# One step of a hybrid decoder trunk: the SSM in chunks of 16 as full-height Toeplitz matmuls over u carried through DRAM, and near half of B's table made by GpSimd

## The chip, the cores and the metric

One Trainium2 chip, all 8 cores (NeuronCores), each with its own eighth of the batch: one prompt sequence of 2048 positions and 16 sample sequences of 8 positions, 2176 rows of 1024 channels. No core talks to another. The metric is the device time of the slowest core in microseconds (us), the median over runs. TensorE multiplies matrices into PSUM (8 banks of 128 x 512 fp32), VectorE, ScalarE and GpSimd work element by element, SyncE (SP) issues transfers; GpSimd issues the transfers of the weights.

## The reference, cut to what matters

```python
xn = rms_norm(x, norm_mix)
b_g, c_g, xc, u = split(xn @ w_in)                  # 512 channels each
conv_out = b_g * causal_conv3(c_g * xc)
# S5 group: 32 groups of 16 channels, 64 complex states each
lam_bar = exp((lam_re + 1j*lam_im) * exp(log_dt))
b_bar = ((lam_bar - 1) / lam)[..., None] * b
h_t = lam_bar * h_{t-1} + b_bar @ u_t
y_t = Re(c @ h_t) + d * u_t
z = gelu(y);  ssm_out = z * sigmoid(z @ w_glu + b_glu)
x = x + concat(conv_out, ssm_out) @ w_out
x = x + (silu(hn @ w_gate) * (hn @ w_up)) @ w_down  # hn = rms_norm(x)
y = rms_norm(x)
```

The last conv rows and the last SSM states are outputs too.

## The kernel before

The rows stand in an order that makes chunks of 8 positions cheap: column s*272+c of every transposed tensor is position s of chunk c (256 prompt chunks, then 16 sample sequences, each one chunk). Tensors are cut in five column parts q of 436 (the last 432).

**Stages.** (1) XN: per 128-row tile t, ScalarE squares x (`sq`, L488), VectorE takes a reciprocal and multiplies x by it and by the norm weight (`xn0`, L793, with a scalar_tensor_tensor at L801 that reads XR and G1B from SBUF), TensorE transposes (`tr`, L259), ScalarE and VectorE cast to XT (`xt`). After 4, 7, 11 and 14 tiles a part of the u projection follows (`proj`, L281). (2) Tables: B's table (state response of a chunk's end to each input position), K's table (Toeplitz kernel over 8 positions), CH (response of each position to the incoming state). VectorE makes B's products PB and their sums TB in full (six operations 128x2048 at L759), TensorE transposes them (`b_table`, L335), ScalarE casts them to BLT. CLR and CLI (C times powers of lambda, six operations 128x2304) feed `k_table` (L350); ScalarE spreads KTS into KT with zeros between groups; GpSimd makes CH from CLR and CLI (L1183, L1185), whose end is the signal CHP("last"). (3) Four blocks j of 128 channels: conv projections `cx(j, q)` (C times x, L294), their product `vx` on VectorE, `halo` and `tap` on ScalarE (L563, L571), two more `taps` on VectorE (L850), B projections `bm` (L298) and `mix` (L841). SSM: `e_prompt` (L303, 64 matmuls with 32 contraction rows per block) gives each chunk's end contribution, `scan_part` (L861) turns it by COS and SIN, scans 256 chunks in 4 x 2 scans of 256 per half block, turns back and writes Z and ZPO; `y_out` (L365) adds 36 Toeplitz matmuls of 128x128x272 (KT times UB at an offset) and 64 narrow ones (CH times Z) per block; `gelu` (L593) writes MIX. `e_sample` (L319) gives the sample states. (4) `glu`, `w_out`, the second norm, gate and up (L421), down (L435), final norm.

**Order.** Every engine's list is written out by hand and runs in order; a wait for a semaphore stands in front of the instruction that needs it, and everything behind it on that engine waits too. PSUM banks go round in rings (`eight` early and late, `four` for projections and outputs, banks 4 to 7 for the scans). A ring's next user waits for the previous holder's reader (`BK.turn`). GpSimd's list holds the weight loads too: `load_win(n)` (L1117) for n of 6 and more waits for the last projection of the weight block that held its buffer.

Of the kernel before, what the change touches and what calls it, by code (L numbers as in the profile page):

```python
# [80 lines left out]
def program(counts, known):  # L81
# [20 lines left out]
    x1_s = nc.dram_tensor("x1_s", [NPOS, D], F32, kind="Internal").ap()  # L102

    with ExitStack() as st, nc.allow_non_contiguous_dma(reason="small param layouts"):
# [21 lines left out]
        ZR = [T("Z%d" % i, 125184 + i * 4352, [128, 2, 4, NC_], BF16) for i in range(2)]
        IDF = T("IDF", 123904, [128, 2, 128])
        G1B = T("G1B", 125184, [128, D])
        KTS = T("KTS", 129536, [128, 512])
        BDR = T("BDR", 67584, [128, 16, 32])  # L130
        NBDI = T("NBDI", 61472 + 2048, [128, 16, 32])
        COS = [T("COS%d" % i, 133888 + i * 8192, [128, 4, NCP]) for i in range(2)]
        SIN = [T("SIN%d" % i, 133888 + i * 8192 + 4096, [128, 4, NCP]) for i in range(2)]
        S1 = T("S1", 150272, [128, 2, 2, NCP])
        S2 = T("S2", 150272 + 4096, [128, 2, 2, NCP])
        S3 = T("S3", 150272 + 8192, [128, 2, 2, NCP])
        PARP = T("PARP", 152320, [128, NPB - NPT])
        WIN = [T("WIN%d" % i, 162560 + i * 2048, [128, 8, 128], BF16) for i in range(NWI)]
        WGLU = T("WGLU", 162560, [128, 4, 512], BF16)
        KT = T("KT", 174848, [128, 4, 8, 128], BF16)  # L140
        CH = T("CH", 183040, [128, 16, 8, 2, 32], BF16)
# [5 lines left out]
        PB = [T("PB%d" % i, o, [128, 8, 16, 16]) for i, o in enumerate((133888, 142080, 87040, 95232))]
        TB = [T("TB%d" % i, o, [128, 4112], BF16) for i, o in enumerate((53248, 183040))]
        CLR = T("CLR", 34816, [128, 16, 9, 16])
        CLI = T("CLI", 34816 + 9216, [128, 16, 9, 16])  # L150
        CLP = T("CLP", 143104, [128, 16, 9, 16])
        q_off = [61472]
        m_off = [199424]

        def qt(name, n=256):
            t = T(name, q_off[0], [128, n])
            q_off[0] += n * 4
            return t
# [1225 lines left out]
```

## Time and profile before

| | us |
|---|---|
| median of 3 runs | 809.97 |
| lowest and highest run | 808.4 and 853.06 |
| profiled execution, span of its slowest core (core 0) | 806.1 |
| spans of the eight cores | 800.7 to 806.1 |
| granted TensorE clock, mean | 0.988 |

A row of a profile names the line of the kernel, the engine, the operation and the tile written and read, then partitions x elements. Durations come from the profiled execution; engine times that overlap don't add up to the span. The page's 40 slices show TensorE near full from 100 us on, and VectorE near full up to 220 us.

### The profile page before, as it was taken

How to read it: one execution, taken by the hardware profiler on the slowest of the kernel's cores; microseconds unless marked ns; L12 is line 12 of the kernel's file. 1: busy time of each engine (PE TensorE's matmuls, PEld its weight loads, DVE VectorE, ACT ScalarE, POOL GpSimd, SP SyncE). 2: the span in 40 equal slices, each digit the busy share in tenths (PEclk: the TensorE clock that was granted, in tenths of full speed). 3: DMA queues.
4: the chain of work that ended last, by engine and by line, in shares of the span. 5: the costliest groups of instructions: out<-in, count | busy, mean ns of one | idle time of the engine just before them, and what ended most of it. 6: DMA issues, size and time to landing. Idle time of an engine off the chain costs nothing.

```text
span 806.1 us, 13070 instructions; the slowest of 8 cores (800.7 to 806.1 us)
## 1 busy us (share of the span) xinstructions
PE 752.6 (93%) x4853; PEld 393.5 (49%) x4876; DVE 373.4 (46%) x543; ACT 256.2 (32%) x488; POOL 63.0 (8%) x97
## 2 busy tenths in 40 slices
PE   1678899999799999999999999999999999999996
PEld 0345555555354555555555555555555444444442
DVE  3779899999935887112222212222221122323332
ACT  6686473454145555111111111111111121111111
POOL 3004060002000001010100100101000000000000
PEclk9998999999799999999999999999999999999999
DMA  8930204115345886242242332422420233333221
GB/s 209 309 83 7 48 4 65 17 24 83 78 106 225 277 244 165 49 76 43 41 78 39 55 64 40 71 48 40 79 40 1 105 105 104 105 105 105 104 99 60
DMA packets 24397, 72.51 MB, mean 90 GB/s; under 512 B 2832, under 2 KB 3856, under 8 KB 24336
## 3 DMA queue, kind: packets, MB, share of 16 engines
q0 software_dynamic: 10368, 24.12, 18.1%
q1 hardware_dynamic: 13680, 47.34, 17.5%
q8 instruction: 41, 0.67, 0.3%
q10 hardware_dynamic: 288, 0.21, 0.1%
q14 instruction: 20, 0.16, 0.1%
HBM read 77.60 MB, written 18.17 MB: 119 GB/s over the span
## 4 chain that ended last, share of the span: by engine, by line
PE 88%; DVE 4%; issue 3%; DMA 2%; ACT 2%; SPq 1%; DVEq 0%; ACTq 0%
PE PSUM L421 40%; PE PSUM L435 20%; PE PSUM L290 13%; PE PSUM L406 7%; DMA XR<-x 2%; PE PSUM L377 2%; PE PSUM L395 2%; PE PSUM L270 1%; PE PSUM L382 1%; PE PSUM L312 1%; DVE S L888 1%; ACT XT L506 1%; ACT JNK L489 1%; PE PSUM L345 1%; DVE XN L801 0%
## 5 line engine op out<-in xcount | busy, mean ns | idle before, releaser
L421 PE MATMUL PSUM<-XT,WGU 128*128 128x436 bf16 (+1 forms) x1760 | 324.0, 347 | 0.0
L421 PEld LDWEIGHTS PSUM<-XT,WGU 128*128 128x128 bf16 x1760 | 171.9, 98 | 151.0
L936 DVE TENSOR_TENSOR ACT<-PSUM,SIL 128x436 bf16<-128x436 f32 (+1 forms) x110 | 67.2, 611 | 252.5 <-PE PSUM L421 252.0
L435 PE MATMUL PSUM<-WD,ACT 128*128 128x512 bf16 x733 | 160.7, 379 | 2.0 <-DVE ACT L936 1.2
L740 ACT ACTIVATE SIL<-PSUM 128x436 f32<-128x436 f32 (+1 forms) x110 | 58.7, 534 | 258.8 <-PE PSUM L421 258.8
L290 PE MATMUL PSUM<-XT,WIN 128*128 128x436 bf16 (+1 forms) x640 | 125.0, 356 | 4.8 <-DVE XT L815 2.7
L435 PEld LDWEIGHTS PSUM<-WD,ACT 128*128 128x128 bf16 x748 | 73.1, 98 | 89.4 <-issue 1.4
L290 PEld LDWEIGHTS PSUM<-XT,WIN 128*128 128x128 bf16 x640 | 62.8, 100 | 62.8 <-issue 12.8
L1108 DVE TENSOR_TENSOR X1R<-PSUM,X1R 128x512 f32<-128x512 f32 x34 | 23.5, 691 | 84.5 <-PE PSUM L435 84.5
L489 ACT ACTIVATE JNK<-X1R 128x1024 bf16<-128x1024 f32 x17 | 18.0, 1057 | 138.4 <-DVE X1R L1108 138.4
L406 PE MATMUL PSUM<-WOUT,MIX 128*128 128x512 bf16 x264 | 60.4, 379 | 0.4
L270 PE MATMUL PSUM<-IDB,XN 128*128 128x128 bf16 x272 | 22.0, 234 | 29.9 <-DVE XN L801 28.3
L406 PEld LDWEIGHTS PSUM<-WOUT,MIX 128*128 128x128 bf16 x272 | 26.1, 98 | 29.0
L1127 POOL DMA_DIRECT2D WGU<-wgu x22 | 11.7, 530 | 358.4 <-PE PSUM L421 255.8
L270 PEld LDWEIGHTS PSUM<-IDB,XN 128*128 128x128 bf16 x272 | 18.8, 105 | 35.5 <-issue 31.3
L1086 DVE TENSOR_TENSOR X<-PSUM,X 128x512 f32<-128x512 f32 x34 | 23.3, 687 | 12.1 <-PE PSUM L406 12.1
L489 ACT ACTIVATE XN<-X 128x1024 bf16<-128x1024 f32 x17 | 18.0, 1057 | 33.0 <-DVE X L1086 33.0
L377 PE MATMUL PSUM<-UB,KT 128*128 128x272 bf16 x144 | 23.9, 296 | 3.8 <-DVE ZPO L907 3.3
L791 DVE RECIPROCAL RS<-RS 128x1 f32<-128x1 f32 (+1 forms) x43 | 6.8, 159 | 37.4 <-ACT RS L494 37.4
L506 ACT CAST XT<-PSUM 128x512 bf16<-128x512 f32 x43 | 23.0, 588 | 1.9 <-PE PSUM L270 1.8
L1113 DVE SCALAR_TENSOR_TENSOR YO<-X1R,RS,G3B 128x1024 f32<-128x1024 f32 x17 | 21.8, 1284 | 2.7 <-DVE RS L791 2.4
L807 DVE SCALAR_TENSOR_TENSOR XN<-X,RS,G2B 128x1024 bf16<-128x1024 f32 x17 | 21.8, 1284 | 2.1 <-DVE RS L791 0.5
(132 smaller groups left out, 522.3 us busy)
## 6 DMA issues: line engine op xcount, KB each, us to landing
WGU<-wgu POOLq DMA_DIRECT2D x22, 512.0 KB, 5.1
XR<-x SPq DMA_DIRECT2D x17, 512.0 KB, 17.0
X<-x SPq DMA_DIRECT2D x17, 512.0 KB, 5.9
x_s<-X SPq DMA_DIRECT2D x17, 512.0 KB, 3.5
X1R<-x_s SPq DMA_DIRECT2D x17, 512.0 KB, 4.1
y<-YO SPq DMA_DIRECT2D x17, 512.0 KB, 2.9
WD<-wd POOLq DMA_DIRECT2D x22, 256.0 KB, 5.9
WIN<-win POOLq DMA_DIRECT2D x16, 256.0 KB, 4.5
```

The costliest lines, as they stand in the source:

```text
L270: mm = e.matmul(PSUM[:, b, kk * 128:(kk + 1) * 128], lhsT=XN[i][:, k * 128:(k + 1) * 128], rhs=IDB[:, :], start=True, stop=True)
L290: mm = e.matmul(PSUM[:, b, 0:hi - lo], lhsT=WIN[i][:, k, :], rhs=XT[:, k, lo:hi], start=(k == 0), stop=(k == 7))
L377: e.matmul(PSUM[:, b, 0:NC_], lhsT=KT[:, j, tau, :], rhs=UB[j][:, (s - tau) * NC_:(s - tau + 1) * NC_], start=(tau == 0), stop=False, skip ...
L406: mm = e.matmul(PSUM[:, b, :], lhsT=MIX[k][:, t * 128:(t + 1) * 128], rhs=WOUT[k][:, half * 512:(half + 1) * 512], start=(k == 0), stop=(k ...
L421: mm = e.matmul(PSUM[:, b, 0:hi - lo], lhsT=WGU[f % 3][:, gi, k, :], rhs=XT[:, k, lo:hi], start=(k == 0), stop=(k == 7))
L435: mm = e.matmul(PSUM[:, b, :], lhsT=ACT_[f][:, t * 128:(t + 1) * 128], rhs=WD[f][:, half * 512:(half + 1) * 512], start=(f == 0), stop=(f ...
L489: e.activation(out=junk, in_=x, func=AF.Square, accum_out=SS[ci][:, t:t + 1]).then_inc(SQ.sem, SQ.up((ci, t)))
L506: e.copy(out=XT[:, hh * 4:hh * 4 + 4, t * 128:(t + 1) * 128], in_=PSUM[:, b, :].rearrange("p (k c) -> p k c", k=4)).then_inc(XTA.sem, XTA. ...
L740: e.activation(out=SIL[n % 2][:, 0:hi - lo], in_=PSUM[:, b, 0:hi - lo], func=AF.Silu).then_inc(SLA.sem, SLA.up((f, q)))
L936: e.tensor_tensor(out=ACT_[f][:, lo:hi], in0=PSUM[:, b, 0:hi - lo], in1=SIL[(5 * f + q) % 2][:, 0:hi - lo], op=MUL).then_inc(ACV.sem, ACV. ...
L1086: e.tensor_tensor(out=xs, in0=PSUM[:, b, :], in1=xs, op=ADD).then_inc(X1V.sem, X1V.up((t, half)))
L1108: e.tensor_tensor(out=xs, in0=PSUM[:, b, :], in1=xs, op=ADD).then_inc(Y1V.sem, Y1V.up((t, half)))
```

## The change

Chunks grow from 8 to 16 positions, as two halves of 8: a prompt chunk c (now 128 of them) has its first half in columns 0 to 127 of each s and its second half in columns 144 to 271, the samples are in 128 to 143. u (UB) is written to DRAM and read back as UG with (position in the half, channel in the group) on the partitions, 128 high, one slice per group of 16 channels. The Toeplitz part is then, per group, one full 128x128x272 matmul (within a half) and one of 128x128x128 (first half into second half); its matrices TT come from a table KW that goes through DRAM. The state parts contract over all 128 rows (`ends`) or over 64 (`y_out`). GELU writes back into UG; z goes through DRAM to MIX's layout before GLU. Projections use a ring of six banks, `ends` banks 6 and 7.

B's table has a near half (second half of the chunk, powers 7 to 0) that GpSimd makes from four products, a difference and a sum, and a far half that is the near one times lambda^8: GpSimd makes the product with the imaginary part (`lam8`), VectorE the rest (`far_half`). C's far half (`far_c`), the copies of samples (`samples`), ZPO (`last_state`) and part of ZN go to GpSimd too.

The core of the diff ("..." where lines are left out):

```diff
@@ tensor
+            def b_table(h, ri, ring):
+                e.wait_ge(*(PP(("tb", ri)) if h else TEV(ri)))
...
+            def k_table():
+                e.wait_ge(*PP("bd"))
+                e.wait_ge(*PV("cli"))
+                bb = [next(six) for _ in range(3)]
...
+            def ends(j):
...
+                e.wait_ge(*LDU[j](0))
...
+                for ri in range(2):
+                    for k in range(4):
+                        for h, lo in ((1, NH1), (0, 0)):
+                            for g in range(2):
+                                ps = slice(64 * g, 64 * g + 64)
+                                mm = e.matmul(PSUM[ps, 6 + ri, k * NCP:(k + 1) * NCP], lhsT=BLT[:, h, ri, 4 * j + k, ps],
+                                              rhs=UG[j][:, 2 * k + g, lo:lo + NCP], ...
+            def y_out(j, k):
...
+                    if j == 0:
+                        e.wait_ge(*LDT(7))
+                        e.wait_ge(*CHP("last"))
...
+                    e.matmul(PSUM[:, b, 0:NC_], lhsT=TT[:, ga, 0:128], rhs=UG[j][:, gl, :], ...
+                    e.matmul(PSUM[:, b, NH1:NC_], lhsT=TT[:, ga, 128:256], rhs=UG[j][:, gl, 0:NCP], ...
+                for h, lo, n in ((0, 0, NH1), (1, NH1, NCP)):
                     for ri in range(2):
+                        for g, b in enumerate(bb):
+                            ps = slice(64 * g, 64 * g + 64)
+                            mm = e.matmul(PSUM[:, b, lo:lo + n], lhsT=CHT[ps, h, ri, 4 * j + k, :],
+                                          rhs=z[ps, ri, k, 0:n], ...
@@ tensor's order (the order before: e_prompt(i+1) in cx(i+1), then bm(i), y_out(i), block by block)
+            cx(0, 0); cx(0, 1); b_table(0, 0, six); k_table(); cx(0, 2); b_table(0, 1, six); cx(0, 3); cx(0, 4)
+            ends(0); cx(1, 0..4); ends(1); cx(2, 0..4); bm(0, 0); ends(2); bm(0, 1); y_out(0, 0); ...; y_out(0, 3)
+            cx(3, q) with y_out(1, q - 1); ends(3); bm(1, q) with y_out(2, q - 1)
+            ends_sample(six); y_out(3, 0..3); bm(2, 0..4); bm(3, 0..4); glu
@@ scalar
+            xc(1, 4)
+            angles(2)
+            tap(0)
+            xc(2, 0)
+            halo(1)
...
             def tap(j):
                 if j == 0:
-                    e.wait_ge(*BTP((3, 3)))
-                    e.wait_ge(*KTM("kt"))
+                    e.wait_ge(*CHP("last"))
...
+            sines(2)
+            sines(3)
+            for k in range(4):
+                gelu(0, k)
+            tap(1)
@@ vector
+            def far_half(ri):
...
+                for a in range(16):
+                    if a % 4 == 0:
+                        e.wait_ge(*TEP((ri, a // 4)))
+                    e.scalar_tensor_tensor(out=TBH[0][ri][:, a, :], in0=row(x)[:, a, :], scalar=LPR[:, a, 8:9],
+                                           in1=row(t)[:, a, :], op0=MUL, op1=op).then_inc(...
...
-            tt(f4(PB[0]), l8q(L9R), b8(bbr), MUL, "pb0", "bbi")
             xn0(6)
-            tt(f4(PB[1]), l8q(L9I), b8(bbi), MUL, "pb1")
             xn0(8)
             xt(0, 5)
-            tt(tbo(0), pbo(0), pbo(1), SUB, "tb0", "pb1")
             xn0(10)
             xt(0, 7)
-            tt(f4(PB[3]), l8q(L9I), b8(bbr), MUL, "pb3")
...
+            e.wait_ge(*TEP((1, 3)))
+            tt(f4(CLR), ch8(O_CR), lam_c(LPR), MUL, "clr0")
+            far_half(0)
+            tt(f4(CLI), ch8(O_CR), lam_c(LPI), MUL, "cli0")
+            vx(0, 0)
+            far_half(1)
+            vx(0, 1)
+            e.wait_ge(*TEV(1))
+            tt(f4(CLP), ch8(O_CI), lam_c(LPI), MUL, "clp")
             tt(f4(CLR), f4(CLR), f4(CLP), SUB, "clr", "clp")
+            tt(f4(CLP), ch8(O_CI), lam_c(LPR), MUL, "clq", "clr")
             tt(f4(CLI), f4(CLI), f4(CLP), ADD, "cli", "clq")
...
+            for i in range(3):
+                scan_part(i, 0)
+                vx(i + 1, 0)
+                scan_part(i, 1)
+                scan_part(i, 2)
+                vx(i + 1, 1)
+                scan_part(i, 3)
+                vx(i + 1, 2)
+                scan_part(i, 4)
+                vx(i + 1, 3)
+                vx(i + 1, 4)
+                if i == 1:
...
+                    for q in range(5):
+                        mix(0, q)
+                if i < 2:
+                    taps(i, 1)
+                    taps(i, 0)
+            for part in range(5):
+                scan_part(3, part)
+                mix(1, part)
+            taps(2, 1)
+            taps(2, 0)
...
+            for q in range(5):
+                mix(2, q)
             taps(3, 1)
             taps(3, 0)
@@ gpsimd
+            def prod(o, lam, b, key):
+                e.tensor_tensor(out=f4(PB[o]), in0=lam_b(lam), in1=bh8(b), op=MUL).then_inc(PP.sem, PP.up(key))
...
+            e.wait_ge(*PV("bbi"))
+            prod(0, LPR, bbr, "pb0")
+            prod(1, LPI, bbi, "pb1")
+            e.wait_ge(*PP("pb1"))
+            e.tensor_tensor(out=f4(PB[0]), in0=f4(PB[0]), in1=f4(PB[1]), op=SUB).then_inc(PP.sem, PP.up("tb0"))
+            prod(2, LPR, bbi, "pb2")
             e.wait_ge(*LDX[6](("x", 16)))
             load_win(4)
             load_win(5)
+            prod(3, LPI, bbr, "pb3")
+            e.wait_ge(*PP("pb3"))
+            e.tensor_tensor(out=f4(PB[2]), in0=f4(PB[2]), in1=f4(PB[3]), op=ADD).then_inc(PP.sem, PP.up("tb1"))
...
+            e.wait_ge(*XNV((0, 13)))
...
+            for ri in range(2):
+                for q in range(4):
+                    lam8((PB[1], PB[3])[ri], LPI, 4 * q, (PB[2], PB[0])[ri], (ri, q))
...
+            load_win(10)
+            load_win(11)
+            for j in range(4):
+                e.wait_ge(*STU[j](1))
+            far_c(0)
+            samples(0)
+            far_c(1)
+            samples(1)
+            last_state(0)
+            far_c(2)
+            load_win(12)
+            load_win(13)
+            far_c(3)
...
+            def lam8(out, t, a, x, key):
+                e.tensor_tensor(out=row(out)[:, a:a + 4, :], in0=row(x)[:, a:a + 4, :], in1=la8(t, a, 128),
+                                op=MUL).then_inc(TEP.sem, TEP.up(key))
+            def far_c(q):
...
+                e.tensor_tensor(out=t0, in0=cr, in1=lr, op=MUL).then_inc(CHP.sem, CHP.up(("a", q)))
+                e.tensor_tensor(out=t1, in0=ci, in1=li, op=MUL).then_inc(CHP.sem, CHP.up(("b", q)))
+                e.wait_ge(*CHP(("b", q)))
+                e.tensor_tensor(out=CHT[:, 1, 0, rows, :], in0=t0, in1=t1, op=SUB).then_inc(CHP.sem, CHP.up(("r", q)))
...
@@ sync
+            def load_z(j):
+                e.wait_ge(*STZ[j](0))
...
+                if j == 2:
+                    e.wait_ge(*MXV((2, 4)))
+                for g in range(8):
+                    e.dma_start(out=MIX[4 + j][16 * g:16 * g + 16, :].rearrange("p (s c) -> p s c", s=8),
+                                in_=zld(j, g)).then_inc(LDZ[j].sem, LDZ[j].up(g, 16))
```

TensorE's order is written here in short form. GLU waits for all four loads of z.

## Rows read from the trace of the kernel before

**Rows 1.** The page: busy time, share of the span and instructions of each engine

```profile
PE 752.6 (93%) x4853; PEld 393.5 (49%) x4876; DVE 373.4 (46%) x543; ACT 256.2 (32%) x488; POOL 63.0 (8%) x97
```

**Rows 2.** Busy time by stretch: stretch, length, each engine, granted clock, DMA

```profile
60.00:80.00 20.00, 16.55 (x114) 9.88 (x115) 19.62 (x14) 13.23 (x24) 9.06 (x9) 0.83 0.03 2
160.00:180.00 20.00, 20.00 (x168) 10.30 (x167) 19.01 (x31) 11.01 (x23) 0.53 (x1) 1.00 0.21 32
200.00:220.00 20.00, 13.84 (x370) 7.09 (x369) 18.37 (x36) 4.84 (x13) 0.80 (x2) 0.75 0.40 91
```

**Rows 3.** TensorE's timeline: start, duration, line, operation, count, idle before

```profile
42.16 6.05 PE L290 MATMUL PSUM<-XT,WIN 128*128 128x436 bf16 x32 [1.35 <-ACT XT L506]
...
75.34 6.00 PE L290 MATMUL PSUM<-XT,WIN 128*128 128x432 bf16 x32
...
86.67 0.45 PE L360 MATMUL PSUM<-CLR,BDR 128*32 128x128 f32 x8
...
224.16 7.53 PE L290 MATMUL PSUM<-XT,WIN 128*128 128x436 bf16 x40
231.53 14.87 PE L395 MATMUL PSUM<-MIX,WGLU 128*128 128x436 bf16 x80
```

**Rows 4.** TensorE's groups by line: busy time, mean ns, idle before

```profile
L377 PE MATMUL PSUM<-UB,KT 128*128 128x272 bf16 x144 | 23.9, 296 | 3.8 <-DVE ZPO L907 3.3 <-ACT MIX L599 0.5
...
L382 PE MATMUL PSUM<-Z,CH 128*32 128x272 bf16 x256 | 14.2, 302 | 0.0
L345 PE MATMUL PSUM<-IDH,TB 128*128 128x128 bf16 x128 | 8.3, 219 | 2.6 <-DVE VX L838 2.5
L312 PE MATMUL PSUM<-UB,BLT 32*128 32x256 bf16 x256 | 7.7, 268 | 0.4 <-ACT UB L518 0.4
L328 PE MATMUL PSUM<-UB,BLT 32*128 32x16 bf16 x256 | 2.4, 172 | 2.3 <-issue 2.3
```

**Rows 5.** VectorE's groups by line and shape

```profile
L857 DVE SCALAR_TENSOR_TENSOR CA<-VX,PARA,CA 128x2176 f32<-128x2176 f32 x8 | 20.7, 2586 | 0.1
L888 DVE TENSOR_TENSOR_SCAN S<-RR,S 128x256 f32<-128x256 f32 x32 | 19.4, 668 | 0.1
...
L893 DVE TENSOR_TENSOR S<-S,COS 128x1024 f32<-128x1024 f32 x8 | 9.7, 1216 | 0.2
...
L759 DVE TENSOR_TENSOR PB<-L9R,bbr 128x2048 f32<-128x2048 f32 x1 | 2.3, 2280 | 0.0
...
L759 DVE TENSOR_TENSOR p<-p,p 128x144 f32<-128x144 f32 x1 | 0.3, 308 | 0.0
```

**Rows 6.** Timeline of VectorE and GpSimd from 109 us on

```profile
109.91 1.88 POOL L1183 CAST CH<-CLR 64x2048 bf16<-64x2048 f32 x1 [0.19 <-POOL CH L1176]
...
110.33 2.02 DVE L904 TENSOR_TENSOR Z<-S,S 128x510 bf16<-128x510 f32 x1
...
111.96 2.13 POOL L1185 TENSOR_SCALAR CH<-CLI 64x2048 bf16<-64x2048 f32 x1 [0.17 <-POOL CH L1183]
112.27 1.84 DVE L907 TENSOR_TENSOR ZPO<-S,S 128x2 f32<-128x2 f32 x1
...
114.03 0.68 DVE L904 TENSOR_TENSOR Z<-S,S 128x510 bf16<-128x510 f32 x1
```

**Rows 7.** VectorE's timeline in the first stage

```profile
24.02 0.42 DVE L759 TENSOR_TENSOR bbi<-bbi,qd 128x256 f32<-128x256 f32 x1
...
27.60 2.48 DVE L801 SCALAR_TENSOR_TENSOR XN<-XR,RS,G1B 128x1024 bf16<-128x1024 f32 x2 [0.17 <-DVE RS L791]
...
41.22 0.68 DVE L815 CAST XT<-PSUM 128x512 bf16<-128x512 f32 x1
```

**Rows 8.** ScalarE's tap; issues of x (ns min, median, max); time to landing

```profile
L580 ACT ACTIVATE CA<-VX,PARA 128x2176 f32<-128x2176 f32 x4 | 8.4, 2106 | 0.0
...
L1230 SPq DMA_DIRECT2D XR<-x x17: 327/421/1388, 1.1 to 34.5; - x17
...
X<-x SPq DMA_DIRECT2D x17, 512.0 KB, 5.9
```

More of the change, by code:

```diff
@@ L126, in program @@
[L126 to L141, printed above, removed]
+            (137984, 142080, 87040, 91136, 95232, 99328, 103424, 107520))]
+        XN = [T("XN%d" % i, 73728 + 2048 * i, [128, D], BF16) for i in range(4)]
@@ L147, in program @@
[L147 to L158, printed above, removed]
+        m_off = [195328]
@@ L256, in tensor @@
             eight = cycle(range(8))
-            four = cycle(range(4))
+            six = cycle(range(6))
             def tr(ci, t):
@@ L662, in scalar @@
             ubs(3)
[L663 removed]
+            masks(1, 0)
+            masks(1, 1)
             sines(0)
             ubs(4)
[L666 to L678 removed]
@@ L714, in scalar @@
-            gelu(3)
+            xc(0, 0)
+            xc(0, 1)
+            masks(0, 0)
+            angles(1)
+            xc(0, 2)
+            masks(0, 1)
+            e.wait_ge(*LDH0(0))
+            for i in range(2):
+                z_const(i)
+                z_h0(i)
+            xc(0, 3)
+            xc(0, 4)
+            sines(1)
+            xc(1, 0)
+            e.wait_ge(*LDCC(0))
+            halo(0)
+            xc(1, 1)
+            xc(1, 2)
+            xc(1, 3)
+            xc(1, 4)
@@ L715, in scalar @@
+            tap(2)
+            for k in range(4):
+                gelu(3, k)
+            tap(3)
             for q in range(5):
@@ L1065, in vector @@
+            taps(2, 1)
+            taps(2, 0)
+            e.wait_ge(*ES("es"))
+            e.wait_ge(*PP("zn"))
+            b = BK.of["es"]
+            znf = PARP[:, 512:1024]
+            e.tensor_tensor(out=znf, in0=PSUM[:, b, :], in1=znf, op=ADD).then_inc(ZNV.sem, ZNV.up("last"))
+            for q in range(5):
+                mix(2, q)
             taps(3, 1)
@@ new lines, in gpsimd @@
+            for j in range(4):
+                e.wait_ge(*STU[j](1))
[8 more added lines that the diff above has]
+            far_c(3)
+            samples(2)
+            samples(3)
+            last_state(1)
+            e.wait_ge(*LDH0(0))
+            e.wait_ge(*CHP("last"))
+            for ri, (c0, c1, op) in enumerate(((LPR, LPI, SUB), (LPI, LPR, ADD))):
+                if ri:
+                    e.wait_ge(*PP(("zn", 0)))
+                e.tensor_tensor(out=ZN[:, ri], in0=H0[:, 0, :, :], in1=l8(c0), op=MUL).then_inc(PP.sem, PP.up(("za", ri)))
+                e.tensor_tensor(out=ZT, in0=H0[:, 1, :, :], in1=l8(c1), op=MUL).then_inc(PP.sem, PP.up(("zb", ri)))
+                e.wait_ge(*PP(("zb", ri)))
+                e.tensor_tensor(out=ZN[:, ri], in0=ZN[:, ri], in1=ZT, op=op).then_inc(
+                    PP.sem, PP.up("zn" if ri else ("zn", 0)))
@@ new lines, in gpsimd @@
+            load_win(15)
+            load_win(14)
+            last_state(2)
+            e.wait_ge(*PJ((6, 4)))
+            load_wout(4)
+            e.wait_ge(*PJ((1, 4)))
+            load_wout(5)
+            load_wout(0)
+            load_wout(1)
+            last_state(3)
+            load_wout(2)
+            load_wout(3)
+            e.wait_ge(*PJ((11, 4)))
+            e.wait_ge(*PJ((7, 4)))
+            for k in range(4):
+                e.dma_start(out=WGLU[:, k, :], in_=wglu_d[k]).then_inc(LDGLU.sem, LDGLU.up(k, 16))
```

828 lines of the change are left out of this document (403 added, 425 removed).

## The prediction, made before the change was run

> **What bounds the kernel now.** I read the busy shares first: TensorE is busy 93% of 806.1 us [rows 1]. Then the stages, as busy time by stretch [rows 2]: in 60 to 80 us TensorE has 16.6 of 20 and VectorE 19.6; in 160 to 180 us TensorE has 20.0 and VectorE 19.0, two engines full at once; in 200 to 220 us TensorE has 13.8 at a mean clock of 0.75, which is what a few waits in a row and tiny matmuls cost. Then TensorE's timeline for the milestones [rows 3]: second part of the u projection at 42.2, its last part done at 81.3, K's table at 86.7, last projection from 224.2, GLU from 231.5. What follows GLU (574.6 us up to the span's end) the change leaves alone, so everything is decided by when GLU starts. The reader should see in rows 2 that taking work from one engine alone can't help there, and that both matter only as long as nobody else holds them up.
>
> **TensorE's work.** The 144 Toeplitz matmuls (23.9 us), the 256 narrow state matmuls (14.2), B's transposes (8.3) and the sample ends (2.4, plus an idle 2.3) are read from their groups [rows 4]. A full-height pair (one block, two groups) has 2x(272+128) columns, then 8 matmuls of 144 or 128 columns in two halves of the array side by side. At the rate of the 272-column rows (the Toeplitz ones: 0.12 to 0.14 us apart) that is 0.34 + 0.24 to 0.48 us; I take 0.7, which makes 16x0.7 = 11 us in place of 38. Bound: 9 to 13. B's transposes halve (-4), sample ends -3.5, block ends 7.7 to some 4 (-4), K's table grows from one bank to just over two (2.0 to 4.6 us, +2.6). Saved: about 36 us of TensorE.
>
> **VectorE's work.** [rows 5] With 128 chunk steps for 256, each 1024-wide product (1.216 us, 32 of them) comes half as often (-19.4), the 512-wide sums too (-5.5), the sixteen Z writes of 0.68 [rows 6] too (-5.4); a scan falls from 0.668 to about 0.37 us (the 256 steps take 2x256/0.96 ns = 0.53, half of it goes), -8.5; the end states leave for GpSimd (-5.8); turns -3, the sample state -3. B's table: six 2048-wide operations (2.28 each, 13.7 us) leave, 32 scalar_tensor_tensor of 128 elements come. A 128x144 tensor_tensor takes 0.307 and the two-scalar form is a little dearer in rows 5; they overlap by some 0.07, so 0.27 each, 8.6 us (bounds 0.2 and 0.33: 6.4 to 10.6). Sum: about -56 us of the 184 between 20 and 220.
>
> **GpSimd's work, and the port.** It gets six products and sums of 128x2048, eight of 128x512 (lam8), 24 of 128x512 (far_c), six of 256, copies and BD's blocks. The trace has no two-operand operation on GpSimd. Nearest rows [rows 6]: a CAST of 2048 elements 1.88 us, a TENSOR_SCALAR 2.13 with a wait in it, 1.90 without. Low end: two operands cost as one, 1.9 us (0.5 for 512). High end: three passes (read, read, write), 6 us (1.55). I take two passes, 4.0 us and 1.05 us, because the same rows show that GpSimd and VectorE use one port in turn: VectorE's Z (0.68 alone) takes 2.02 and ends right after the CAST; a two-column tensor_tensor of 0.15 takes 1.84 and ends with the TENSOR_SCALAR; between the two, each got one instruction. An engine that has one way in will fetch two operands one after the other.
> The Trainium skill, GPSIMD Engine Reference, 3.1 "Elementwise — side-by-side cycle accounting", gives a measured 4497 ns for a tensor_tensor of 2048 fp32 elements (2293 ns on VectorE, which rows 5 bear out with 2.28): by it the sum below would be some 5 us longer, so this page speaks against moving B's table there.
>
> **First delay: XN.** Today [rows 7] the pair XN 4, 5 starts at 27.6 and takes 2.48 us, and the cast behind XN 9 at 41.2 lets the second projection part go at 42.2. XN reads two SBUF operands. GpSimd starts at 25.0 (bbi is done at 24.4, the longer power table adds 0.5). In turns: first product 25.0 to 29.0, XN4 to 30.3, second to 34.3, XN5 to 35.6, difference to 39.6, XN6 to 40.9, third product to 44.9, XN7 to 46.2, XN8 to 47.8 (GpSimd waits for x tile 16), fourth product to 51.8, XN9 to 53.1, its cast 53.7. So the second part goes at 53.8 instead of 42.2. That VectorE no longer makes PB itself helps nothing here, because it waits. Behind it the transposes, casts and squares keep their distance: the last u part ends at 92.9 (81.3 before), +11.6.
>
> **Second delay: K's table.** GpSimd's queue is in order: XN13 (69.5), four memsets 2.1, eight BD copies with waits and turns 7.5, copy 2, lam8 8x1.05 = 8.4: 89.4. Only then VectorE may start CLR (it waits for the last lam8). CLR 2.2, far_half 4.3, CLI 2.2, vx 0.5, far_half 4.3, vx 0.5, four 2048-wide at 2.3: cli at 112.5. TensorE did its first four conv projections by 98.9 and B's far half by 99.8, and waits 12.8 us (clock down to half behind it). k_table ends at 119 (6.5), two projections, the last B table, four projections: 129.
>
> **Third delay: far_c.** GpSimd's load_win(10) and (11) stand ahead of far_c and wait for the last projections of block 0: 129. From there 24x1.05, sixteen waits for semaphores of 0.17 (the gap between its two) [rows 6], two window loads, samples: 31 us alone; scan 0 on VectorE has 14 two-operand instructions in the same time, +6: CHP("last") at 166. ScalarE's tap(0) waits for it, xc(2,0) and everything of ScalarE stands behind tap(0); VectorE's taps(0) waits for tap(0), and scan 1 and vx(2,0) stand behind that. TensorE has six banks: three pairs of block 2 (to 156), then it stands.
>
> **The rest, a chain through VectorE.** tap 2.1, two taps 5.0 [rows 8, 5], products 2.4, vx: vx(2,0) at 177. Scan 1 with the other vx and two turns 12.5: 189.5. mix(0,4) waits for its projection, which waits for banks that gelu(0) frees only after four sines: 198.6. tap(1), taps(1) 8: 206.7. Scan 2 with vx(3) 13.4, TensorE's last pair and ends(3) 3.6: 223.7. Scan 3 with mix(1) 13.4: 237. tap(2) 2.1, taps(2) 5: 244.2. bm(2) starts here, 7.5 (40 matmuls in 7.53) [rows 3], at half clock in part +1.7, mix 0.6: 254. taps(3) 5: 259.1. bm(3) 7.5: GLU at 266.6, +35.1 against 231.5.
> **DRAM trips** I cost at nothing: u is stored by 98 and needed at 129; K's rows have from 121 to 188; z of block 3 needs mix(2,4) (254), then 16 issues of 0.42 and 5.9 to land [rows 8], 266.6, just under bm(3). Without that cover, each us counts in full.
> **Sum.** 806.1 + 35.1 = 841.2 for the profiled execution. The median of the runs, 809.97, lies 3.9 above its span: 845.
>
> **Rivals.** (A) GpSimd's two operands cost as one. Then XN is not held (VectorE's lighter list pays for it), lam8 is done at 72.5, cli 95.6, block 0 at 111, CHP("last") 132, and the same chain of 101 us ends at 233: +2, 812. For: 1.9 us for one operand. Against: one shared port. (B) The other side, faster: the stalls after K's table do not bind and TensorE alone does, deciding if CHP("last") comes before TensorE reaches block 2 (before 126 with cli at 96). Then 96 + 5 (k_table) + 56 projections of 1.49 (83) + B, ends, outputs, samples 17 + the wait for taps(3) 5.6 = 207: -24, 786. For: rows 2, both engines are relieved by 36 and 56 us. Against: far_c is 24 operations after block 0 in any case. (C) As forecast, and the small rows of z (544 B) land late: two loads of 8 pieces at twice the time, +10 to +15: 857. (D) The arbitration lets VectorE pass more often than in turns: -8 early, -5 at far_c, some -5 more: 827; that lies inside the forecast's own range, 822 to 862.
>
> **How the numbers follow.** Forecast with D 0.57, C 0.10, A 0.20, B 0.13. A measurement here tells about 2% (16 us) from no change: 793.8 to 826.2 is "same". Faster: B, 0.12. Same: A and a little of D, 0.23. Slower: 0.65. Range: the high end is GpSimd between two and three passes (+26 by three) or C, 866; the low end takes in A, 804.
>
> **What would show it.** Right: XN starts several us apart between 27 and 53 with XN durations of 3 to 5 us; GpSimd two-operand 2048 near 4 us; second u part near 54; K's table near 112 with TensorE idle ahead of it at half clock; ScalarE's CA activation waiting on GpSimd until near 166; TensorE idle 20 us in block 2; two idle times, ahead of bm(2) and bm(3). Wrong: GpSimd products near 2 us, XN at 1.28, TensorE without a gap of 10 us between 90 and 180. Most exposed is the price of GpSimd's operation, then the chain after CHP("last"), which I worked out in order by hand.

## The result, and the profile after

The changed kernel is slower: 5.55% over the kernel before (ratio 1.0555, 95% interval 1.0536 to 1.0574), a median of 854.94 us where 845.0 was forecast. The ratio leaves out executions in which a whole die was clearly slowed at a lower granted clock; of those that are left, one of two in e2, one of five in e9, one of four in e10 and seven of nine in e12 still have two to four cores at 0.93 to 0.96 that take some us longer, and why e12 has so many is open. The profiled execution has a span of 851.9 us on its slowest core, core 4. First the page of that core, busy time and share:

```profile
PE 746.9 (88%) x4412; PEld 388.1 (46%) x4412; DVE 352.9 (41%) x510; ACT 239.1 (28%) x484; POOL 134.1 (16%) x158
```

Against [rows 1] TensorE and VectorE have less to do, GpSimd twice as much, and the span grew by 45.8. So the time is idle time. The windows (length, each engine's busy time, granted clock, DMA) answer to [rows 2]:

```profile
20.00:40.00 20.00, 8.13 (x40) 4.52 (x41) 19.55 (x15) 10.08 (x21) 15.72 (x4) 1.00 0.86 267
60.00:80.00 20.00, 15.11 (x130) 9.55 (x129) 9.97 (x14) 16.59 (x37) 8.50 (x12) 1.00 0.00 1
160.00:180.00 20.00, 10.61 (x49) 4.86 (x47) 4.57 (x3) 3.97 (x9) 12.75 (x14) 0.83 0.16 27
...
240.00:276.00 36.00, 23.54 (x128) 11.31 (x127) 15.98 (x15) 6.62 (x10) 4.79 (x10) 0.76 1.02 198
```

In 160 to 180 us both engines were full; now TensorE has 10.6 of 20, VectorE 4.6, and GpSimd 12.8: two fast engines wait for the slow one. In 20 to 40 us VectorE is busy all the time and TensorE hardly, which means that VectorE's instructions have become long. Its timeline says which:

```profile
24.23 9.60 DVE L838 SCALAR_TENSOR_TENSOR XN<-XR,RS,G1B 128x1024 bf16<-128x1024 f32 x2 [0.17 <-DVE RS L828]
...
34.68 9.38 DVE L838 SCALAR_TENSOR_TENSOR XN<-XR,RS,G1B 128x1024 bf16<-128x1024 f32 x2 [0.17 <-DVE RS L828]
...
44.31 10.79 DVE L838 SCALAR_TENSOR_TENSOR XN<-XR,RS,G1B 128x1024 bf16<-128x1024 f32 x2 [0.17 <-DVE RS L828]
```

Two XN took 2.48 us before [rows 7], 9.4 to 10.8 now. Beside them runs GpSimd, whose products of 2048 take 3.84 us alone and 4.82 in turns:

```profile
24.14 3.84 POOL L1192 TENSOR_TENSOR PB<-LPR,bbr 128x2048 f32<-128x2048 f32 x1 [13.35 <-DVE bbi L796]
27.94 4.82 POOL L1192 TENSOR_TENSOR PB<-LPI,bbi 128x2048 f32<-128x2048 f32 x1
32.90 5.30 POOL L1198 TENSOR_TENSOR PB<-PB,PB 128x2048 f32<-128x2048 f32 x1
```

TensorE's timeline from there to the GLU (start, duration, idle before and what ended it) answers to [rows 3], where the second u part began at 42.16 and the GLU at 231.53:

```profile
55.96 8.03 PE L300 MATMUL PSUM<-XT,WIN 128*128 128x436 bf16 x32 [11.03 <-DVE XT L852]
...
115.94 0.68 PE L341 MATMUL PSUM<-CLR,BD 128*32 128x128 f32 x8 [13.79 <-DVE CLI L796]
...
175.90 3.06 PE L300 MATMUL PSUM<-XT,WIN 128*128 128x436 bf16 x8 [8.36 <-ACT XC L597]
183.46 7.53 PE L300 MATMUL PSUM<-XT,WIN 128*128 128x436 bf16 x32 [4.49 <-DVE VX L900]
...
248.16 0.39 PE L393 MATMUL PSUM<-UG,TT 128*128 128x272 bf16 x1 [6.37 <-DVE PARP L1076]
...
266.10 10.23 PE L300 MATMUL PSUM<-XT,WIN 128*128 128x436 bf16 x40 [6.09 <-DVE CA L920]
```

Six stops, and the last line shows what a stop also costs: the 40 matmuls of a projection take 7.53 us at full clock, 10.23 after 6.09 us of idleness (the mean clock of 240 to 276 us is 0.76). The GLU begins at 276.16 us on this core. ScalarE's row ahead of the stops at 175.90 and 183.46 names who held block 2: `tap(0)` waited for far_c's last write.

```profile
173.24 2.11 ACT L618 ACTIVATE CA<-VX,PARA 128x2176 f32<-128x2176 f32 x1 [14.41 <-POOL CHT L1168]
```

Everything behind the GLU takes 575.7 us, 574.6 before. So the GLU's start is the measure of all that follows. It differs from core to core by up to 8 us; over the eight cores its mean is 229.2 us before and 273.1 after, +43.9.

### The profile page after: what moved, and what is told of

It is laid out like the page before. It is cut to its first block, busy times and chain, and to the rows that moved or that the text cites. A ratio compares the mean times of both kernels' runs of the same rounds, so it can differ in the third digit from the quotient of the medians.

```text
span 851.9 us, 12255 instructions; the slowest of 8 cores (843.7 to 851.9 us)
## 1 busy us (share of the span) xinstructions
PE 746.9 (88%) x4412; PEld 388.1 (46%) x4412; DVE 352.9 (41%) x510; ACT 239.1 (28%) x484; POOL 134.1 (16%) x158
## 4 chain that ended last, share of the span: by engine, by line
PE 78%; DVE 9%; issue 4%; POOL 4%; ACT 2%; DMA 2%; SPq 1%; DVEq 0%; ACTq 0%; POOLq 0%
PE PSUM L440 38%; PE PSUM L454 19%; PE PSUM L300 9%; PE PSUM L425 7%; DMA XR<-x 2%; PE PSUM L414 2%; DVE CA L920 1%; DVE XN L838 1%; DVE S L946 1%; PE PSUM L280 1%; DVE TB L871 1%; PE PSUM L341 1%; ACT JNK L529 1%; POOL PB L1151 1%; ACT CA L618 1%
## 5 line engine op out<-in xcount | busy, mean ns | idle before, releaser
L300 PE MATMUL PSUM<-XT,WIN 128*128 128x436 bf16 (+1 forms) x640 | 138.9, 379 | 40.8 <-DVE XT L852 15.6
L777 ACT ACTIVATE SIL<-PSUM 128x436 f32<-128x436 f32 (+1 forms) x110 | 58.6, 532 | 259.0 <-PE PSUM L440 258.9
L300 PEld LDWEIGHTS PSUM<-XT,WIN 128*128 128x128 bf16 x640 | 65.1, 105 | 107.2 <-issue 60.7
L454 PEld LDWEIGHTS PSUM<-WD,ACT 128*128 128x128 bf16 x748 | 73.1, 98 | 89.5 <-issue 1.4
L838 DVE SCALAR_TENSOR_TENSOR XN<-XR,RS,G1B 128x1024 bf16<-128x1024 f32 x17 | 44.0, 2625 | 1.5 <-DVE RS L828 1.2
L920 DVE SCALAR_TENSOR_TENSOR CA<-VX,PARA,CA 128x2176 f32<-128x2176 f32 x8 | 19.9, 2483 | 20.9 <-ACT CA L618 20.5
L597 ACT COPY XC<-PSUM 128x436 f32<-128x436 f32 (+1 forms) x20 | 10.4, 522 | 60.7 <-PE PSUM L300 35.4
```

The lines of the kernel that those rows point to most:

```text
L300: mm = e.matmul(PSUM[:, b, 0:hi - lo], lhsT=WIN[i][:, k, :], rhs=XT[:, k, lo:hi], start=(k == 0), stop=(k == 7))
L454: mm = e.matmul(PSUM[:, b, :], lhsT=ACT_[f][:, t * 128:(t + 1) * 128], rhs=WD[f][:, half * 512:(half + 1) * 512], start=(f == 0), stop=(f ...
L777: e.activation(out=SIL[n % 2][:, 0:hi - lo], in_=PSUM[:, b, 0:hi - lo], func=AF.Silu).then_inc(SLA.sem, SLA.up((f, q)))
L838: e.scalar_tensor_tensor(out=XN[u % 4][:, :], in0=XR[u % 10][:, :], scalar=RS[0][:, u:u + 1], in1=G1B[:, :], op0=MUL, op1=MUL).then_inc(XN ...
L920: e.scalar_tensor_tensor(out=caf[j], in0=vf[:, k * NC_:k * NC_ + 8 * NC_], scalar=PARA[:, A_CW + 3 * j + k:A_CW + 3 * j + k + 1], in1=caf[ ...
```

## The experiments

Each kernel is the changed one with the edit shown. "GLU" is the mean start over eight cores; the ratio is to the kernel before on the same chip (807 to 810 us).

| run | ratio | 95% interval | GLU, us |
|---|---|---|---|
| after | 1.0555 | 1.0536 to 1.0574 | 273.1 |
| e1_g1_psum | 1.0356 | 1.0334 to 1.0379 | 259.0 |
| e2_near_vector | 1.0414 | 1.0361 to 1.0466 | 260.9 |
| e3_farc_first | 1.0409 | 1.0393 to 1.0426 | 262.3 |
| e4_tap_free | 1.0502 | 1.0479 to 1.0524 | 267.7 |
| e5_es_first | 1.0567 | 1.0550 to 1.0583 | 273.6 |
| e6_es_taps3 | 1.0558 | 1.0537 to 1.0579 | 272.1 |
| e8_c_first | 1.0492 | 1.0476 to 1.0508 | 268.2 |
| e7_all | 1.0136 | 1.0114 to 1.0159 | 240.0 |
| e9_all_z_free | 1.0188 | 1.0163 to 1.0214 | 240.5 |
| e10_z_alone | 1.0610 | 1.0577 to 1.0642 | 271.8 |
| e11_near_vector_all | 1.0197 | 1.0178 to 1.0215 | 241.9 |
| e12_weights_last | 1.0080 | 1.0052 to 1.0108 | 227.2 |
| e13_weights_last_after | 1.0455 | 1.0439 to 1.0470 | 261.7 |

**The port.** e1_g1_psum:

```
+ (ScalarE) e.copy(out=PSUM[:, 6:8, :], in_=G1B[:, :])
- in1=G1B[:, :]
+ in1=PSUM[:, 6:8, :]        # XN's vector; transposes and u projection on banks 0 to 5
```

> The changed kernel, but the gain vector of XN's products is copied once by ScalarE to two PSUM banks and read from there, so that XN reads one SBUF operand and one PSUM operand instead of two SBUF operands; the transposes and the u projection use six banks instead of eight. GpSimd's six products run on as they are. Theory (GpSimd's two-operand work holds XN through the SBUF port that they share): XN's mean falls from 2.6 us to 1.3 to 1.5 us, the second u part ends at 44 to 47 us instead of 56.0, the last at 82 to 86 instead of 93. What follows waits for GpSimd's own chain (lam8 until 92, then cli), so only a part of it reaches the GLU: 2 to 6 us less, 849 to 853 us against 854.9. Rival 1 (XN is slow for another reason, its operands' rows or late x tiles): XN stays at 2.6 us and the second u part at 56. Rival 2 (six banks hold TensorE): the u parts end later than 56 and 93 us although XN is fast.

Measured: GLU 14.1 us earlier, 2% of the time, where 2 to 6 were expected. GpSimd's timeline (first two lines) and VectorE's (last two) in the same stretch:

```profile
26.48 3.84 POOL L1195 TENSOR_TENSOR PB<-LPR,bbr 128x2048 f32<-128x2048 f32 x1 [14.15 <-DVE bbi L799]
30.29 3.84 POOL L1195 TENSOR_TENSOR PB<-LPI,bbi 128x2048 f32<-128x2048 f32 x1
```
```profile
26.58 2.47 DVE L841 SCALAR_TENSOR_TENSOR XN<-XR,RS,PSUM 128x1024 bf16<-128x1024 f32 x2 [0.17 <-DVE RS L831]
...
29.90 2.47 DVE L841 SCALAR_TENSOR_TENSOR XN<-XR,RS,PSUM 128x1024 bf16<-128x1024 f32 x2 [0.17 <-DVE RS L831]
```

Both engines work side by side at the speed that each has alone, though GpSimd's list is the same. GpSimd's products are shorter too (3.84 for 4.82 us). What counts is that its memsets no longer wait until 73.2 us for XN 13 but start at 60.0, and that the copies into BD behind them meet no XN: `lam8` ended at 77.0 us instead of 92.3 and `cli` at 100.5 instead of 115.7. The expectation had kept GpSimd's chain fixed; it was held by XN as much as XN by it. The Trainium skill has the rule in SBUF — State Buffer, "Who interferes with whom": outside its 2-port modes an instruction of VectorE with at most one SBUF input stays out of GpSimd's way, one with two collides with a GpSimd instruction that reads SBUF. The trace agrees, 1.28 us against 4.8. Rival 1 and rival 2 fall (the second u part starts at 41.1 us and the last is done at 78.4).

e2_near_vector puts the near half's six operations back on VectorE (`prod` and the two sums leave GpSimd, four `tt(f4(PB[..]), ...)` products and two sums stand between the XN calls).

> One part of the change undone: the near half's four products, one difference and one sum of 2048 go back to VectorE, between the XN products where the kernel before had them; GpSimd keeps the casts, b8, BD, lam8 and far_c. Theory (shared port plus the lam8 chain behind GpSimd's six operations): XN back to 1.3 us, second u part at 46 to 50 us, lam8 done at 78 to 84 us instead of 92.3, K's table at 103 to 110 instead of 115.9, GLU 10 to 16 us earlier, 839 to 845 us. It stays slower than before, since far_c still holds tap(0) and the end of the SSM stalls. Rival (the move to GpSimd is harmless, VectorE is the bound of the early stage): VectorE's 13 us more push the table of C back, GLU not earlier than 276, 855 us or more.

GLU 12.2 us earlier; `lam8` done at 77.0, `cli` at 100.4, as in e1. The ratio has a wide interval, and e1's lies at its low end. The six cores of the profiled execution whose granted clock was 0.96 or more begin the GLU at 258.5 us in the mean, e1's eight at 259.0: the two can't be told apart. VectorE's 13 us more cost nothing at this point, so the rival falls: it was not short of time there, it was waiting. Two remedies with the same effect and only the port in common settle the first delay.

**far_c and tap(0).** e3_farc_first changes GpSimd's order: `far_c(0), samples(0), far_c(1), samples(1), load_win(10), load_win(11), far_c(2), far_c(3), last_state(0), load_win(12), load_win(13)`.

> GpSimd's order alone: far_c(0), samples(0), far_c(1), samples(1) before the weight loads 10 and 11, then far_c(2), far_c(3), and only then last_state(0) and loads 12 and 13. Theory (far_c is late because it stands behind loads that wait for TensorE's block 0, and holds tap(0) and so vx(2,0)): far_c starts at 118 to 121 us instead of 138, its last at 151 to 157 instead of 173.1, vx(2,0) at 167 to 172 instead of 182.7, GLU 10 to 14 us earlier, 841 to 845 us. Rival (VectorE itself is the bound there, tap(0) was only the last of several waits): far_c is 18 us earlier and GLU less than 4 us earlier.

far_c ends at 156.4 us, and ScalarE's row of `tap(0)` has no wait in front of it:

```profile
160.82 1.28 ACT L580 ACTIVATE SIN<-PARA,F 128x128 f32<-128x128 f32 x4
162.00 2.09 ACT L618 ACTIVATE CA<-VX,PARA 128x2176 f32<-128x2176 f32 x1
```

`vx(2,0)` at 171.4, GLU 10.8 us earlier: as the theory has it. The order of two weight loads cost a quarter of the 43.9 us.

e4_tap_free leaves the order and takes the buffer away:

```
- CT = [T("CT%d" % i, 52224 + 8192 * i, [128, 16, 8, 16]) ...]     # reaches into CA[0]
+ CT = [T("CT%d" % i, 52224 + 2048 * i, [128, 4, 128]) ...]        # far_c waits for ("i", q - 1)
- (tap(0)) e.wait_ge(*CHP("last"))
+ (tap(0)) e.wait_ge(*STU[2](1)); e.wait_ge(*STU[3](1))
```

> far_c's scratch is cut to 4 rows and moved out of the buffer of the convolution sums, so tap(0) waits for the stores of u alone and not for far_c's last; far_c stays as late as it is. Theory: tap(0) runs at 155 to 162 us, vx(2,0) at 165 to 172 instead of 182.7 though far_c still ends at 172 to 176, GLU 9 to 14 us earlier, 841 to 846 us: the wait was false sharing of a buffer. Rival (far_c's end binds through y_out(0) and mix(0,0), which still wait for it): GLU less than 4 us earlier.

GLU 5.4 us earlier, half of the expectation. `tap(0)` ran at 160.3 and `vx(2,0)` at 170.6 us, as expected, but two of far_c's products beside taps(0) took 3.04 and 3.23 us for 1.05, then VectorE's scan ran beside far_c, which now ended only at 179.9. VectorE's timeline:

```profile
174.04 7.23 DVE L947 TENSOR_TENSOR_SCAN S<-RR,S 128x128 f32<-128x128 f32 x8
181.20 0.58 DVE L901 TENSOR_TENSOR VX<-PSUM,XC 128x436 f32<-128x436 f32 x1
```

Eight scans take 2.63 us elsewhere, 7.23 here. The wait for the buffer was false, but it had also kept the two engines out of each other's way; freeing it bought some of the time back as contention. `vx`, which reads PSUM, keeps its 0.58.

**K's table.** e8_c_first: the products into CLR and CLI and far_half(0) go ahead of the wait for the last `lam8`, CLP moves to PB[0]'s room, far_half(1) goes behind `cli`.

> VectorE's order in front of K's table, and CLP in another place: the first two products of C run in the 12 us in which VectorE waited for lam8, and the far half's second sixteen operations come behind cli. Theory (K's table waits for a chain of VectorE that starts only when lam8 is done): cli ends at 105 to 109 us instead of 115.7 even if lam8 is held up some us by VectorE, K's table starts 7 to 10 us earlier, GLU 4 to 9 us earlier, 846 to 851 us. Rival (the products and lam8 take the port from each other by turns, so the idle 12 us can't be used): lam8 ends 4 us or more later than 92.3, cli not before 112, GLU less than 3 us earlier.

`cli` at 110.8, K's table 4.8 us earlier, GLU 4.9. Between theory and rival: the twelve idle us are only half usable. CLR and CLI held GpSimd's copies, `lam8` ended 6 us later (98.3), and far_half(0) in turns with it took 9.74 us for 4.29.

**The end of the SSM.** e5_es_first puts the wait for ES and the addition into `znf` ahead of `taps(2, 1)`; e6_es_taps3 also puts both `taps(3, ·)` ahead of `mix(2, 0..4)`.

> Only the addition that reads the bank of ends_sample is moved, on VectorE, from behind taps(2) to ahead of it. Theory (y_out(3,2) stands 6.4 us for that bank, a wait the prediction did not have; bm(2) stands for taps(2) as well): TensorE's idle time at 242 us goes, bm(2) starts at 248 to 249 us instead of 250.5, GLU 2 to 5 us earlier, 850 to 853 us against 854.9. Rival (taps(2) alone sets bm(2), the bank is covered by it): GLU 0 to 1 us earlier.

> As the last, and taps(3) ahead of mix(2,0..4) on VectorE, so that bm(3) needs not wait for mix(2). It tells whether z's way through DRAM is covered: load_z(2) waits for mix(2,4), whose end moves from 260.8 to about 260 to 262, while bm(3) would end at 256 to 262 instead of 276. Theory of the prediction's rival C (z's loads land late): GLU stands idle behind the loads of z and begins at 272 to 276 us, no or little gain over the last run; 848 to 853 us. If z's rows are quicker than that: GLU at 262 to 268 us, 841 to 847 us.

No gain in either that the runs can tell. TensorE's timeline of e5 on its slowest core shows the bank's stall gone (y_out(3) goes through, 0.79 us from block to block), then a wait for taps(2) in its place, and a new one ahead of the GLU:

```profile
243.16 0.28 PE L393 MATMUL PSUM<-UG,TT 128*128 128x272 bf16 x1 [0.23 <-issue]
...
243.94 0.29 PE L393 MATMUL PSUM<-UG,TT 128*128 128x272 bf16 x1
...
251.05 9.18 PE L300 MATMUL PSUM<-XT,WIN 128*128 128x436 bf16 x40 [4.15 <-DVE CA L920]
266.28 10.08 PE L300 MATMUL PSUM<-XT,WIN 128*128 128x436 bf16 x40 [6.05 <-DVE CA L920]
279.16 6.05 PE L414 MATMUL PSUM<-MIX,WGLU 128*128 128x436 bf16 x32 [2.79 <-DMA MIX<-z_s]
```

The bank was not free of cost, though. In the changed kernel `taps(2)` ends at 247.4 us, but behind it stand the addition and two blocks of y_out(3), and `bm(2)` starts at 250.5; in e5 it starts 0.35 us behind `taps(2)`. Counted from the end of ends(3), so that the cores can be compared, `bm(2)` starts after 20.0 to 20.1 us on every core of e5 and after 22.7 to 22.8 on every core of the changed kernel: 2.7 us for the bank. Of these z took back 0.3 to 3.0 us on each of the eight cores, where only two had waited for it before. The rest, some 1 us, is less than the cores differ in when they reach ends(3).

In e6 bm(2) and bm(3) run through to 268.5 us, and the GLU begins at 277.6 all the same:

```profile
277.58 7.63 PE L414 MATMUL PSUM<-MIX,WGLU 128*128 128x436 bf16 x25 [9.04 <-DMA MIX<-z_s]
```

The eight cores stood 7.8 to 10.4 us. The z trip that the forecast had costed at nothing lies right under the compute.

**All together.** e7_all is e1, e3, e4, e5 and e8.

> Five edits together: XN's vector in PSUM, far_c ahead of the loads, tap(0) freed, the ends_sample addition ahead of taps(2), C's products first. Single gains at the GLU by the runs so far: 15 us for XN's vector, 10 for far_c's place (freeing tap(0) gave 4 alone and is nearly the same wait), 3 to 8 for C's products and 2 to 5 for the bank. Theory (separate delays in one chain, which add up): GLU at 240 to 248 us, 818 to 827 us, still slower than before. Rival (one chain on VectorE binds behind all of them, so that they overlap): GLU at 252 us or later, 831 us or more.

1.0136, GLU at 240.0: the delays add up. The five ratios lie 4.5 points under the changed kernel's in sum (0.0199 + 0.0146 + 0.0053 - 0.0012 + 0.0063 = 0.0449), the five together 4.2.

e9_all_z_free adds a rewired end (main lines; TensorE's order is bm(2,0), the sample ends, bm(2,1), then y_out(3,k) and bm(2,k+2) in turn):

```
- CA = [T("CA0", 60928, ...)] * 3 + [T("CA3", 103424, ...)]
+ CA = [T("CA0", 60928, ...)] * 2 + [T("CA2", 43520, ...), T("CA3", 103424, ...)]
+ (ScalarE) tap(2) behind halo(2), tap(3) ahead of gelu(3)
+ (VectorE) taps(2) around vx(3, 4), taps(3) among mix(2); each mix(2, q) waits for mix(2, q - 1)
+ (SyncE)   load_z(2) right behind store_z(2), load_z(3) behind store_z(3), load_x2(0) and (1) behind both
- (load_z(2)) e.wait_ge(*MXV((2, 4)))
+ (load_z(2)) e.wait_ge(*MXV((1, 4)))
```

> The five edits together and the end of the SSM rewired: the third convolution sum gets a buffer of its own (the room of MIX2 and MIX3, in which mix(2) writes in place), so tap(2) and taps(2) run before scan 3, tap(3) before gelu(3), and z(2), z(3) are loaded without waiting for mix(2); TensorE puts bm(2) between and before y_out(3). Theory (the stalls at the end of the SSM are chains through one shared buffer, not TensorE's or VectorE's work): TensorE has no idle stretch over 3 us between ends(3) and the GLU, GLU at 224 to 231 us instead of 240.7, 803 to 811 us, level with the kernel before or under it (its runs: 808). Rival (z's way through DRAM, some 11 to 14 us from y_out(3)'s end, is then the last): GLU stands idle behind z's loads and begins at 232 us or later, 812 us or more.

e10_z_alone is that end in the changed kernel (with e5's move):

> The end of the SSM rewired in the changed kernel as it is, nothing else (the addition of ends_sample is ahead of taps(3) as well). It prices the last of the delays, which the prediction had not: theory: GLU 12 to 17 us earlier, 838 to 843 us. Rival (only the sum counts, the end alone moves little as moving the bank's reader and taps(3) alone gave nothing): 849 us or more.

e11_near_vector_all is e9 with e2's remedy for e1's:

> As e9, but the near half's six operations on VectorE and XN's vector in SBUF as in the kernel before, instead of GpSimd's six with the vector in PSUM. If freeing the port is all that the vector in PSUM gave, both remedies give the same: within 0.5% of e9. If GpSimd's share is worth having once the port is free, this one is 4 to 13 us slower (VectorE's 13 us more).

The theory of e9 and e10 fell; e9 came out as its rival has it, and e10 is not faster than the changed kernel. TensorE had no idle stretch over 3 us up to the end of bm(3) at 222.7 us (core 2 of e9), and then stood 14.3 us. SyncE's queue of that core: z(2) stored at 203.79, loaded from 212.62; z(3) stored at 218.81, loaded from 230.96, 12.2 us from the issue of a store of 544 KB to the first load behind it; then TensorE's row.

```profile
203.79 0.34 SPq L1375 DMA_DIRECT2D z_s<-UG  x1
212.62 5.37 SPq L1384 DMA_DIRECT2D MIX<-z_s  x8
218.13 0.57 SPq L1408 DMA_DIRECT2D zpo<-ZPO  x1
218.81 0.61 SPq L1375 DMA_DIRECT2D z_s<-UG  x1
230.96 3.63 SPq L1384 DMA_DIRECT2D MIX<-z_s  x8
```
```profile
236.96 13.29 PE L415 MATMUL PSUM<-MIX,WGLU 128*128 128x436 bf16 x56 [14.29 <-DMA MIX<-z_s]
```

All eight cores stood, 12.5 to 18.4 us. e11 equals e9 (1.0197 and 1.0188): a second time the two remedies for the port are alike. Open was why z is slow. Between 205 and 225 us the windows of e9 give the DMA engines a share of 0.99 to 1.08; GpSimd had issued seven output weights, WGLU and the first gate weights between 202.8 and 216.3 us, 2816 KB. e12_weights_last and e13_weights_last_after put those behind z:

```
+ (GpSimd) WGLU and load_wout(7) ahead of last_state(3)
+ (GpSimd) e.wait_ge(*LDZ[3](7)), then load_wout(5, 0, 1, 2, 3, 6) and load_gu(0)
+ (SyncE)  e.wait_ge(*LDWO(6)) ahead of G2B and load_x2(2) to (7)
```

> As e9, with the weights for the GLU and the output projection in another order: WGLU and two of the eight output weights before z(2) is stored, the other six, the first gate weights, G2B and the x tiles from 2 on only after z(3) has landed. In e9 the GLU stood 12 to 18 us for z's loads: z(3)'s store was issued at 218.8 us and its loads only at 231.0. Theory (z's transfers wait in the queues of the DMA engines behind 2.5 MB of weights): the store takes 3 to 4 us, the loads land 222 to 228 us, TensorE's idle time ahead of the GLU falls to 0 to 5 us, GLU at 224 to 231 us; the output projection may wait 0 to 5 us for its weights; 804 to 812 us. Rival (z's rows of 544 bytes and two trips are slow in themselves): the wait stays over 10 us and nothing is won, 817 us or more.

> As e10 (the changed kernel with only the end of the SSM rewired), with the same order of the weights. Theory: the 13 to 16 us that TensorE stood for z in e10 fall to 0 to 5, GLU at 256 to 264 us, 838 to 846 us. Rival (rows slow in themselves): 850 us or more.

```profile
218.84 0.34 SPq L1373 DMA_DIRECT2D z_s<-UG  x1
222.71 3.61 SPq L1382 DMA_DIRECT2D MIX<-z_s  x8
```
```profile
230.24 16.92 PE L415 MATMUL PSUM<-MIX,WGLU 128*128 128x436 bf16 x80 [4.81 <-DMA MIX<-z_s]
```

The same store, at the same time, takes 3.9 us, with the same rows of 544 bytes. Over the eight cores it is 2.8 to 4.7 us against 11.3 to 12.8 in e9. The windows of 215 to 220 us (core 2 of e9, then core 5 of e12; the last but one figure is the DMA share) show what stood ahead of it, 1.08 against 0.09:

```profile
215.00:220.00 5.00, 5.00 (x35) 2.64 (x30) 1.62 (x4) 0.69 (x2) 1.06 (x2) 1.00 1.08 144
215.00:220.00 5.00, 5.00 (x45) 2.81 (x43) 3.00 (x4) 1.37 (x4) 0.00 (x0) 1.00 0.09 31
```

Whether z's data or only its semaphore came late stays open: the Trainium skill says in DMA: Bandwidth & Descriptors, "Queues, rings and completion order", that the semaphore of a transfer lands only after every earlier write of that DMA engine, across its queues; no run here tells the two apart. The idle time ahead of the GLU falls to 2.9 to 5.7 us on the eight cores; what of it is left to win is not shown. e13 wins 1% over the changed kernel and 1.5% over e10, whose rewired end it shares.

e12 starts the GLU at 227.2 us in the mean, 45.9 us ahead of the changed kernel, which had lost 43.9: the delays named here are as large as the whole loss. That is two us ahead of the kernel before, and they are given back: its GLU lasts 16.2 to 17.7 us (14.87 before), at a lowered clock after the last wait, and from its start to the end of the span the cores take 575.8 to 577.4 us (574.5 to 574.8 before). The profiled execution took 808.4 us, against 807.0 in the mean for the kernel before, 0.2% more; the rest of the 1.0080 lies in the cores at 0.95 named with the result. No version here beats the kernel before.

## Why the prediction was right in its sign and 10 us short

The mechanism held: GpSimd's work holds XN, the chain behind it holds K's table, far_c holds `tap(0)`, and the rest follows through VectorE. The GLU was forecast 35.1 us later and came 44.6 us later on the slowest core. The steps of the sum against that core:

| step | forecast, us | measured, us | late by |
|---|---|---|---|
| second u part starts | 53.8 | 56.0 | 2.2 |
| last `lam8` done | 89.4 | 92.3 | 2.9 |
| `cli` done | 112.5 | 115.7 | 3.2 |
| block 0's projections done | 129 | 136.8 | 7.8 |
| far_c done | 166 | 173.1 | 7.1 |
| `vx(2,0)` | 177 | 182.7 | 5.7 |
| ends(3) done | 223.7 | 227.7 | 4.0 |
| `taps(2)` done | 244.2 | 247.4 | 3.2 |
| `bm(2)` starts | 244.2 | 250.5 | 6.3 |
| `bm(3)` starts | 259.1 | 266.1 | 7.0 |
| GLU starts | 266.6 | 276.2 | 9.6 |

**The steps that failed** are three terms of this sum. First, the way from `cli` to the end of block 0, taken as 16.5 us, was 21.1: K's table took 7.0 us at half clock for 6.5, the last B table waited 2.4 us for KW in its bank, and the projections behind ran in part at half clock. Second, the sum lets `bm(2)` start with the end of `taps(2)`, so the bank of the sample ends stands in it at nothing; with the two blocks of y_out(3) that wait for it, it cost 3.1 us, and e5, which frees the bank, closes that gap to 0.35. Third, `bm(3)` was taken as 7.5 us, full clock, although the forecast itself has TensorE idle ahead of it; it took 10.1. These add up to 10.3 us. `cli` was 3.2 us late before them, and the stretches between gave about 4 back; 1.5 of these lie in the sum itself, whose terms behind 166 (2.1, 5.0, 2.4) give 175.5 for `vx(2,0)` and not 177.

**TensorE's work.** y_out costs 0.79 us a block at full clock, 12.6 in all (0.7 and 11 forecast, bound 13). The saving of about 36 us does not show as such: up to the GLU TensorE is busy 179.3 us, 187.6 before, at a mean granted clock of 0.87 against 0.96. The same 640 projection matmuls take 138.9 us, 125.0 before: 13.9 us that the stops cost them beyond the idle time.

**VectorE's work.** It falls from 195.7 us up to the GLU to 175.1, not by 56, since XN alone grew from 21.2 to 44.0 us beside GpSimd. The forecast has those waits in its first delay; where the rest of the difference lies is not shown, and that total is no term of the path above.

**GpSimd's price.** Taken 4.0 us, measured 3.84 with a broadcast operand; 1.05 for 512, measured 1.04. Where both operands are read in full and nothing is in the way it is 4.52 and 4.51 us (the difference at 34.28 us and the sum at 49.41 in e1). That agrees with the 4497 ns that the Trainium skill states in GPSIMD Engine Reference, 3.1. Rival A fell with the first row.

**First delay.** Right in mechanism and size, and in both directions: in the forecast XN waits for GpSimd's products, and GpSimd's memsets wait for XN 13 (69.5 forecast, 73.1 measured). e1 and e2 show what the two are worth together, 15 us of `lam8`. Rival D (VectorE passes more often) has no support: each XN waits one GpSimd instruction.

**Third delay.** Right in mechanism: TensorE idle 13.8 us ahead of K's table (12.8), far_c behind the two loads and 35.2 us long (37).

**DRAM trips.** "At nothing" held for the changed kernel as it stands (on six of eight cores TensorE did not wait for z at all, on two 1.24 and 0.95 us), and for the reason that was named: bm(3) covers it. Rival C had the right place and the wrong mechanism: not small rows but weights queued ahead, and 12 to 18 us (e9, e10, e11), not 10 to 15, once the cover is gone.

**Rival B.** It fell with the idle time ahead of K's table, and with the delays taken away e12's GLU is at 227.2, not 207.

## What to carry to other kernels

Before moving work to GpSimd, list which of VectorE's instructions in that stretch read two operands from SBUF: beside GpSimd's they hold each other, both ways (XN in e1), and one operand in PSUM frees both. List the waits by semaphore across the two engines as well, since a late XN 13 held GpSimd longer than the port did. After a chain of waits is cut, ask what transfer it had been hiding and what stands ahead of that transfer in the DMA queues. And cost what follows a stop at the lowered clock: the same 40 matmuls took 7.53 us at full clock and 10.23 behind a stop.
